# Attention scores of a hybrid decoder: contracting over all 128 rows, with the other head's queries set to zero

## What was changed

The query tile gets a second plane: `QT[b]` is [128 x 2 x 2048]. Plane x holds the queries of the pair's head x in rows 64*x to 64*x+63, and zeros in the other 64 rows. A score matmul then takes all 128 rows of `KT` (the keys of both heads) as stationary operand and all 128 rows of plane h % 2 as moving operand; the other head's keys meet zeros. The number of matmuls and their columns, their PSUM places, and the work of ACT and DVE stay as they are. POOL writes the zeros (4 memsets of 64 x 2048 bf16) at the start of the block, the load of the queries becomes two DMAs of 64 rows each, and SP waits with the first two of these loads until the zeros of their buffer are written.

```diff
-        self.QT = [M.bf(TC) for _ in range(2)]
+        self.QT = [M.bf(2, TC) for _ in range(2)]
...
+        self.zeros = sem("att_zeros")
...
             e.dma_start(out=self.KT[b], in_=k.KT[rows, :]).then_inc(self.kq_in[b], 16)
-            e.dma_start(out=self.QT[b], in_=k.QT[rows, :]).then_inc(self.kq_in[b], 16)
+            if hp < 2:
+                e.wait_ge(self.zeros, 2 * (hp + 1))
+            for x in range(2):
+                half = slice(64 * x, 64 * x + 64)
+                e.dma_start(out=self.QT[b][half, x, :], in_=k.QT[128 * hp + 64 * x:128 * hp + 64 * x + 64, :]).then_inc(self.kq_in[b], 16)
...
     def keys(self, h, d, sg, r):
-        p = slice(64 * (h % 2), 64 * (h % 2) + 64)
         start = TC + 128 * d * sg + r
-        return self.KT[(h // 2) % 2][p, start:start + 127 * d + 1:d]
+        return self.KT[(h // 2) % 2][:, start:start + 127 * d + 1:d]
 
     def queries(self, h, d, s0, s1, r):
-        p = slice(64 * (h % 2), 64 * (h % 2) + 64)
-        v = self.QT[(h // 2) % 2][p, :].rearrange("p (q a i) -> p q a i", q=4, a=4)
+        v = self.QT[(h // 2) % 2][:, h % 2, :].rearrange("p (q a i) -> p q a i", q=4, a=4)
...
         if c == 0:
-            e.wait_ge(self.kq_in[b], 32 * (h // 4 + 1))
+            e.wait_ge(self.kq_in[b], 48 * (h // 4 + 1))
...
     def pool(self):
         e = self.k.nc.gpsimd
+        yield -1
+        for n in range(2):
+            for x in range(2):
+                half = slice(64 - 64 * x, 128 - 64 * x)
+                if n or x:
+                    e.wait_ge(self.zeros, 2 * n + x)
+                e.memset(self.QT[n][half, x, :], 0.0).then_inc(self.zeros, 1)
```

## The computation

```python
HEAD_DIM, N_HEADS, BLK = 64, 16, 128
DILATED = ((128, 1), (512, 4), (2048, 16))          # (window, dilation)

def band_dilated_attention(q, k, v, bias_k, dil, kper):
    # blocks of 128 queries (per residue modulo dil) meet the 128 keys of their own
    # block and the 128 keys of the block before
    s = jnp.einsum('bnqrhe,bnkrhe->bnrhqk', qb, kb) * ATTN_SCALE     # sum over e = 64
    s = jnp.where(valid, s + bias, -jnp.inf)
    lse = jax.nn.logsumexp(s, axis=-1)
    p = jnp.exp(s - lse[..., None])
    return jnp.einsum('bnrhqk,bnkrhe->bnqrhe', p, vb), lse

def merge_by_denominator(outs, lses):               # the three dilations of a head
    w = jax.nn.softmax(jnp.stack(lses), axis=0)
    return jnp.sum(w[..., None] * jnp.stack(outs), axis=0)
```

## Baseline

| what | value |
|---|---|
| timed runs, us | 2881.78, 2804.17, 2877.32 (median 2877.32) |
| the profiled execution, us | 2799.42 |
| span of its slowest core (core 6), us | 2797.8 |
| spans of the 8 cores, us | 2763.7 to 2797.8 |
| mean granted PE clock of the 8 cores | 0.811 to 0.816 |
| PE busy in the span | 2300.0 us (82%) |
| DVE, ACT, POOL busy | 1244.2, 733.5, 798.5 us |

### Its profile

The page is one execution under the profiler, slowest core; times in us unless marked ns, Lnnn a source line. Parts: engine busy times, 40 slices in busy tenths (PEclk is TensorE's granted clock), DMA queues, the critical chain, the costliest instruction groups (busy, mean ns, idle before and its releaser), DMA issues. The chain is left out here.

```text
span 2797.8 us, 42731 instructions; the slowest of 8 cores (2763.7 to 2797.8 us)
## 1 busy us (share of the span) xinstructions
PE 2300.0 (82%) x14071; PEld 1168.8 (42%) x14071; DVE 1244.2 (44%) x2312; ACT 733.5 (26%) x1195; POOL 798.5 (29%) x1147
## 2 busy tenths in 40 slices
PE   5768999689996989999999937788888844659997
PEld 2323444334443445455545423444444434544442
DVE  0542545525401555354656526465555611115665
ACT  0112212354111112112112113555556511111111
POOL 1104778777721344100000000122222221111222
PEclk9888999899997999999999968555555555559998
DMA  9577763254924766555535343433332266643332
GB/s 157 101 128 156 167 135 100 71 109 116 194 56 125 189 139 179 156 133 133 118 87 137 84 108 105 124 87 99 107 85 86 49 118 184 173 136 108 136 136 79
DMA packets 343943, 341.93 MB, mean 122 GB/s; under 512 B 244096, under 2 KB 292272, under 8 KB 334320
## 3 DMA queue, kind: packets, MB, share of 16 engines
q1 hardware_dynamic: 326048, 231.91, 29.8%
q0 software_dynamic: 13072, 92.62, 18.1%
q10 hardware_dynamic: 4608, 14.68, 1.9%
HBM read 301.47 MB, written 113.35 MB: 148 GB/s over the span
## 5 line engine op out<-in xcount | busy, mean ns | idle before, releaser
L322 PE MATMUL ps<-big 128*128 128x512 bf16 (+2 forms) x6304 | 1311.9, 366 | 137.2 <-DMA big<-wft 39.9
L322 PEld LDWEIGHTS ps<-big 128*128 128x128 bf16 (+1 forms) x6304 | 575.6, 99 | 816.3 <-issue 203.7
L1006 POOL TENSOR_TENSOR big<-big 128x4 f32<-128x4 f32 (+6 forms) x768 | 338.2, 440 | 112.5 <-POOL big L1006 5.0
L455 ACT ACTIVATE big<-ps 128x512 bf16<-128x512 f32 (+1 forms) x200 | 171.5, 863 | 603.2 <-PE ps L322 446.1
L1806 DVE TENSOR_TENSOR big<-big 128x512 bf16<-128x512 bf16 x336 | 194.8, 594 | 231.4 <-ACT big L1776 228.8
L1776 ACT ACTIVATE big<-ps 128x512 bf16<-128x512 f32 x384 | 225.7, 597 | 218.1 <-PE ps L1740 165.8
L2120 PE MATMUL ps<-big 128*128 128x512 bf16 (+1 forms) x1088 | 249.3, 383 | 13.7 <-DMA big<-b_out 13.7
L1764 PE MATMUL ps<-big 128*128 128x128 bf16 (+1 forms) x832 | 155.0, 330 | 86.6 <-DVE big L1806 43.3
L1806 POOL TENSOR_TENSOR big<-big 128x512 bf16<-128x512 bf16 x48 | 61.8, 1288 | 463.4 <-ACT big L1776 463.4
L2120 PEld LDWEIGHTS ps<-big 128*128 128x128 bf16 (+1 forms) x1088 | 101.0, 98 | 144.0 <-issue 32.7
L636 POOL CAST big<-big 128x512 bf16<-128x512 f32 (+1 forms) x66 | 97.5, 1483 | 221.0 <-ACT big L596 209.0
(11 more groups left out here) (179 smaller groups left out, 2369.3 us busy)
## 6 DMA issues: line engine op xcount, KB each, us to landing
big<-xq POOLq DMA_DIRECT2D x15, 2048.0 KB, 19.1
big<-wft POOLq DMA_DIRECT2D x48, 512.0 KB, 7.9
UT<-big SPq DMA_DIRECT2D x128, 128.0 KB, 2.2
big<-UT SPq DMA_DIRECT2D x32, 512.0 KB, 7.6
big<-xr SPq DMA_DIRECT2D x16, 1024.0 KB, 6.2
y_o<-big POOLq DMA_DIRECT2D x16, 1024.0 KB, 4.6
VS<-big SPq DMA_DIRECT2D x64, 192.0 KB, 2.6
big<-VS SPq DMA_DIRECT2D x16, 768.0 KB, 7.7
```

Of the source, the lines that this page charges most:

```text
L322: inst = e.matmul(out, lhsT=lhsT, rhs=rhs, start=kt == 0, stop=kt == 15)
L455: e.activation(out=dst, in_=src, func=AF.Copy).then_inc(self.out["a"], 1)
L1006: self.pc.step(self.k.nc.gpsimd.tensor_tensor(out=o, in0=a, in1=b, op=op))
```

## Forecast, written ahead of the run

PE at the low clock was taken to bound the attention, except for an ACT, DVE and POOL chain at each head's end. Savings of 73 (fifteen heads) + 9 (first head) - 4 (start) = 78 from 2799 gave 2721 us, range 2688 to 2802.

## Timing with the edit

Faster: a run takes 3.1% less time than it did.

The changed kernel's runs took 2764.92, 2715.29, 2714.73 and 2725.56 us, median 2720.43; those of the kernel before, with one more beside them, 2881.78, 2804.17, 2877.32 and 2801.64, median 2840.74. The ratio of after to before is 0.9691, 95% interval 0.966 to 0.9723, so 3.1% faster, some 87 us of 2802. In both kernels a few executions run one die at a lower clock than the other and are left out of the ratio; the profiled one of after (2764.92) is such, so I read it on a core of the die that was not disturbed, core 3, and compare it with core 3 of before.

The account below looks back on a forecast made before the run.

Parts of the forecast that it names:

- the two causes: In the attention: PE's changes of row count go, and PE's clock rises from 0.50 in part of each head.
- The crossings: PE in the attention: 0.113 us lost at each change between 64-row and 128-row matmuls, 0.226 per chunk, all taken as gone.
- The rival that the change doesn't do what it says: The 0.113 us belongs to the switch between S and V, not to the rows; nothing gained, 2803 us; chance 0.05.
- The clock: PE's clock in the attention rises from 0.50 in the 14 streamed chunks after 5.6 us, not around a head's end.
- 2744 if it didn't: Rival: PE's clock stays at 0.50 through the attention; 55 us less, 2744 us; chance 0.20.
- What is next late: At the high clock the loop of 4 chunks sets 0.53 a chunk; two POOL products add 1.1 us; a head takes 26.7.
- The chain that PE doesn't set: E(27) to E(37) at a head's end: 16.2 us of ACT, DVE and POOL, shortened only by 0.2 to 0.5.
- The first head and the start: First head takes 16.6 us in place of 26, 9 less; the stage starts 4 us later, queries waiting for POOL's memsets.
- KT's bytes used the time: Case for the stage's start: if bytes rather than issue set it, KT's transfer uses the time and the delay is about 0.
- The slower rival: Strided 128-row weight loads show, 0.15 us for each of 1104; 88 us slower, 2887; decides from 0.07 per load; chance 0.05.

Follow-up runs that it names:

- the half-filled kernel: The kernel before with scores and values both on rows 0 to 63, half of each value sum left out: ratio 0.9803 to before, 55 us faster.
- the square: Four kernels, us against before: half rows with crossings 0, half without -55, full rows with crossings -61, full without (the changed kernel) -87.
- the gate experiment: The changed kernel with the gate on DVE in four pieces of 512 columns instead of one POOL instruction: ratio 0.9534 to before.
- the experiment: The changed kernel with an extra matmul of 8 columns on 64 rows ahead of each S(g): ratio 0.9783 to before, about 26 us above the changed kernel.

## Review

### Why the prediction came out right, and where its steps were off

The direction, the two causes and the size came out as forecast: 78 us predicted, 87 measured by the ratio. The 9 us between are made of steps that missed. That 2721 meets the median of 2720 so closely is luck: the forecast starts from an execution of 2799.4, and the median has the 2764.92 in it; the other three average 2718.5.

*The crossings.* Predicted as tied to the row count and worth 0.113 each at the low clock. Right: the steps are 0.43 after the change, and the half-filled kernel shows it without any other row count in play. The rival that the change doesn't do what it says is out.

*The clock.* Predicted to rise in the stretch that PE streams, with 2744 if it didn't. It rose, and the square shows that the filled rows are the reason. The prediction had named both crossings and rows and not said which. It took PE as 85% busy over 510 us; the whole stage shows 417 of 512, 81%. Its map of the clock was wrong in the detail: it put the low level around a head's end and the high one after 5.6 us of dense work behind E(37). In the trace the clock is still high up to E(27), low for 3 us, high again from 1851 to 1858, though PE waits there twice, low while PE waits for the blocked product, and high again from 1865, some 3.3 us after E(37). By the forecast the clock is low for 15.9 + 5.6 of a head's 26.7 us, a mean of 0.60; it is 0.75. Around a head's end that changes nothing, as PE isn't the last there. Behind E(37) it does: the low stretch was mis-sized, 5.6 us for 3.3.

*What is next late.* The 14 chunks were given 5.6 + 4.05 + 1.1 = 10.8 us and took 9.6; the shorter low stretch accounts for 2.3 x (1 - 0.54/0.86) = 0.9 of it. In the stretch from 1865 ten exponentials take 5.46 us, 0.54 apart: the pace forecast. POOL's products took the rest: 1.1 was forecast for two, but the first falls in the low stretch, where the prediction itself calls it hidden, and the second holds E(27) up by 0.8 (1871.20, where the pace gives 1870.43). Over all heads the 14 chunks take 9.8 in the mean. A head: 26.0 for 26.7. The fifteen steps from gate to gate on core 3 sum to 467.6 us before and 386.2 after: 81 saved for 73.

*The chain that PE doesn't set.* E(27) to E(37) was forecast at 15.9 and stayed at 16.3 (16.2 before). Right in kind, and the gate experiment shows what holds it: with the gate off POOL no product is long any more, and a head is 2.7 us shorter. The Trainium skill ("SBUF — State Buffer", Who interferes with whom) has the rule for it: a VectorE instruction with two inputs in SBUF and a GpSimd instruction that reads SBUF contend for a shared port pair; one holds it to its end, and the other waits. The trace agrees with 4.23 us of gate beside 4.63 for two products that take 0.43 each alone.

*The first head and the start.* The start was put at 4 us. On core 3 the queries were issued 3.0 us later (1732.87 before, 1735.85 after), but V(0), counted from KT's issue, came only 1.3 later and the first exponential 0.4. That KT's bytes used the time was one case of the prediction; no run isolates it. This term was too high by 2.7. From its first exponential to the next head's, core 3 took 30.2 us before and 22.3 after: 7.9 saved, 9 forecast. From KT's issue to the first gate, which holds both terms, it took 54.3 us before and 45.8 after: 8.5 saved where 9 - 4 = 5 were forecast. With the 81 of the fifteen steps that makes 90, for the 89.2 between the spans. So the two terms that missed most are the steps from head to head (8 too low) and the start.

*The slower rival.* Weight loads of 128 strided rows hardly came into the open. At the low clock S takes its bare 0.43. At the high clock it takes 0.22 with two loads, but 0.28 with four, 0.06 more than the columns; whether that is the loads no run shows. It is less than the 0.07 per load from which the rival decides, and PE isn't the last there.

In the experiments three expectations missed. Reordering in pairs gave 43 us where 24 were expected; the order also takes V(33) and S(37) out of the way between the blocked product and E(37), as the same order in the changed kernel shows. That ACT would go on during the block was wrong. And moving the gate gave 44 us for 45 to 60, with heads of 23.3 for 22.5.

### What to carry to other kernels

Where PE alternates between matmuls of different contraction rows, look at the start-to-start times at each crossing and multiply by their number; padding the small ones with zeros to the full rows costs no columns. Look also at the granted clock of such a stretch: at 0.50 over a long stretch that shows PE busy, half-filled rows are a suspect of their own, and the gain from filling them is bounded by the engine that is next late. A long instruction on POOL beside short products on DVE may be the real length of a wait that the profile puts down to DVE.

### What the runs showed of the hardware

A crossing between 64 and 128 rows cost 0.113 us at the low clock in the kernel before. In the experiment two crossings and 8 columns cost 0.27 at the low clock and 0.24 at the high, so nearly the same at both. A stream of 64-row matmuls stayed at the low clock for 460 us; a stream on 128 rows went up even with two crossings in every chunk. A product of 0.43 us on DVE lasted 4.3 us beside POOL's gate of 4.23, once in each head. A memset of 64 x 2048 bf16 took 1.8 us on POOL (four in 7.55 us with the waits between them).
